# Expert weights loaded in runs of 4 KB, with the features of x permuted to match

## The chip, the cores and the metric

The kernel runs on one core of a Trainium2 chip. The metric is the device time of one execution in microseconds; of several runs the median is taken.

## What is computed

Two blocks of two layers each act on 256 tokens of 1024 features. The change lies in the second block, whose layer is a mixer of three kinds of attention, then a norm, a grouped mixture of experts, and a norm again:

```python
for l in range(DEPTH):
    ...
    h = layer_norm(DEEPNORM_ALPHA * h + mix, ln1_g[l], ln1_b[l])
    ffn = grouped_moe(h.reshape(b * seq, d), router_w, router_bias,
                      exp_w_gate[l], exp_w_up[l], exp_w_down[l]).reshape(b, seq, d)
    h = layer_norm(DEEPNORM_ALPHA * h + ffn, ln2_g[l], ln2_b[l])
```

In `grouped_moe` a router picks two of 16 experts for each token. An expert is `silu(h @ w_gate) * (h @ w_up)`, times the token's gate, then `@ w_down`. `w_gate` and `w_up` are 1024 x 512 per expert, `w_down` is 512 x 1024, all float32.

## The kernel before

Every weight comes from HBM by SP's queue, in units of at most 1 MB (2048 float32 per partition on 128 partitions). Four rings of SBUF hold them: `raw` with three slots for the projections, and for the experts also `raw_more` (three) and `raw_deep` (six), so that twelve units can be loaded in advance. The projections of both blocks are split into a high and a low part by ACT and DVE and multiplied three times (L1932, L2104); expert weights are used as loaded, in float32.

Expert weights make 96 units per layer (`expert_weights`, L564): for expert e, units 0 to 3 are gate and up, each by two halves of 512 rows x 512 columns, and units 4 and 5 are down, each all 512 rows of one half of the columns. SP's program (L685 to L691) loads gate and up of expert e, then down of expert e - 1; each load first waits until the slot's earlier unit has been read (L679), then issues one DMA (L680). A unit is put into SBUF as

```python
src.rearrange("(k p) n -> p k n", p=P)
```

so partition p holds rows p, 128 + p, 256 + p and 384 + p, each a run of 512 float32 or 2 KB.

PE's order of the experts is written out by hand in `gathered_experts` (L2312). The chosen tokens, at most 64 per expert, are gathered by a product with a selection (L2250, `gather`). For each expert e PE does the first half of gate and up, scatters expert e - 2 (L2296), turns expert e - 1 (L2284, L2286), does the second half of gate and up, gathers a part of the tokens of the group after (L2250, not for the last four experts), and does down of expert e - 1. Gate and up, and the two halves of down, run as `side_by_side` (L2254, matmuls in L2265): it awaits both units, then multiplies chunk by chunk, alternately with each unit, on the two halves of the array's columns. ACT takes `silu` (L1027) and the results (L1032), DVE the product (L1817).

Ahead of the experts DVE's `layer_norm` (L1541) writes x, the normalized tokens, in its last pass (L1561), two instructions of 128 x 1024, one per 128 tokens. PE then turns x (L2123), the router's logits are made of the turned x and `rw` (L2226), and the gather reads x as its stationary operand, 128 features at a time. After the last scatter DVE forms `ALPHA * x + y` into `cen` (L1837), again two instructions of 128 x 1024, `y` being the four PSUM banks of `mp`, and `layer_norm` follows on `cen`. In DVE's program `lk(ins)` links an instruction to the next: it counts a semaphore up and DVE waits for it.

The router's weights are loaded once, by one DMA of POOL's queue (L739), in a list of small loads that all count on `params2_in`; DVE waits for the whole count at L1614, PE at L2218. Where an expert has more than 64 tokens, `every_expert` (L1847, L2339) runs in place of `gathered_experts`; this input doesn't take it.

Of the kernel before, what the change touches and what calls it, by code (L numbers as in the profile page):

```python
# [29 lines left out]
ALU = mybir.AluOpType  # L30
# [3 lines left out]
P = 128  # L34
# [200 lines left out]
def program(nc, A, out):  # L235
    with ExitStack() as top:
# [6 lines left out]
        def counted(name, per, prime=0, per2=0):  # L243
            return Count(sem(name), per, prime, per2)
# [250 lines left out]
        y_halves = counted("y_halves", 0, 0, 2 * NE)  # L495
        y_added = counted("y_added", 0, 0, NE + 1)
        x2_sum = counted("x2_sum", 0, 0, 2)
        y_taken = counted("y_taken", 0, 0, 2)

        chosen = counted("chosen", 0, 0, 1)  # L500
        chosen_sum = counted("chosen_sum", 0, 0, 1)
# [62 lines left out]
        def expert_weights(l, e, i):  # L564

            if i < 4:
                return A["exp_w_gate_2" if i % 2 == 0 else "exp_w_up_2"][l, e, 4 * P * (i // 2):4 * P * (i // 2 + 1), :]
            return A["exp_w_down_2"][l, e, :, COLS * (i - 4):COLS * (i - 3)]

        def slot(buf, n, units, cols):  # L570
            return parts_of(buf[:, n], units, cols)
# [22 lines left out]
        def early(n):  # L594

            part = raw[:, n] if n < RAW else raw_deep[:, n - RAW]
            return parts_of(part, 2, D)

        def job_width(j):
            return MQ if j < MH else DW if j < MH + 2 * DH else FW  # L600
# [24 lines left out]
        @block.sync  # L625
        def _(sp):
            sp.dma_start(ident[:, :], A["c_ident"]).then_inc(ident_in, 16)
            sp.dma_start(crows[:, :], A["c"][0].rearrange("(a p) -> a p", p=P)).then_inc(c_in, 16)

            def load_early(n):  # L630
                src, units, cols = weights(("ada", n), 0)
                sp.dma_start(early(n), src.rearrange("(k p) n -> p k n", p=P)).then_inc(early_in[n], 16)

            load_early(0)
            sp.dma_start(x[:, :, :], A["x"].rearrange("b (t p) d -> p (b t) d", p=P)).then_inc(x_in, 16)
            for n in range(1, 2 * ADA):
                load_early(n)
            def load_group(item, l, g):
                src, units, cols = weights(item, l)
                sp.dma_start(slot(raw, g % RAW, units, cols),  # L640
                             src.rearrange("(k p) n -> p k n", p=P)).then_inc(landed[g % RAW].sem, 16)

            for g, item in enumerate(RING1[0:2]):
                sp.wait_ge(*raw_read[g % RAW].at(0, g // RAW))
                load_group(item, 0, g)
            load_early(2 * ADA)
            for name, tile in (("c_freq", freq[:, :]), ("c_mask", mask[:, :]),
                               ("c_count", count[:, :, :].rearrange("p a t -> p (a t)")),
                               ("c_order", order[:, :, :].rearrange("p a n -> p (a n)")),
                               ("c_lam", lamc[:, :, :].rearrange("p l n -> p (l n)"))):  # L650
                sp.dma_start(tile, A[name]).then_inc(consts_in, 16)
            for l in range(LAYERS):
                for g, item in enumerate(RING1):
                    if l == 0 and g < 2:
                        continue

                    sp.wait_ge(*raw_read[g % RAW].at(l, g // RAW))
                    if item == ("split", 2 * WIN_COLS.index(0)):

                        sp.sem_inc(column_0, 1)  # L660
                    if item[0] == "ada" and item[1] >= 6 * ADA:

                        sp.sem_inc(column_0, 1)
                        if l < LAYERS - 1:
                            load_group(item, l, g)
                        else:
                            sp.sem_inc(landed[g % RAW].sem, 16)
                    else:
                        load_group(item, l, g)
            for l in range(LAYERS):  # L670
                def load(n, src, units, cols):
                    part, there, read, before = ring2(n)
                    if n == S2_MOE + RAW:

                        sp.wait_ge(*oa_ready.at2(l, 1))
                    if n == S2_MOE + 2 * RAW:

                        sp.wait_ge(*w_used.at2(l, S2_MOE))
                    sp.wait_ge(*read.at2(l, before))  # L679
                    sp.dma_start(parts_of(part, units, cols), src.rearrange("(k p) n -> p k n", p=P)).then_inc(there.sem, 16)  # L680

                for s in range(S2_MOE):
                    src, units, cols = weights2(s, l)
                    load(s, src, units, cols)
                for e in range(NE + 1):  # L685
                    if e < NE:
                        for i in range(4):
                            load(unit_at(e, i), expert_weights(l, e, i), 4, COLS)
                    if e:
                        for i in range(4, 6):  # L690
                            load(unit_at(e - 1, i), expert_weights(l, e - 1, i), 4, COLS)  # L691

            sp.wait_ge(*h_ready.at2(LAYERS, 0))
            sp.dma_start(out.rearrange("b (t p) d -> p (b t) d", p=P), x[:, :, :]).then_inc(out_done, 16)
            sp.wait_ge(out_done, 16)

        @block.gpsimd
        def _(pool):
# [37 lines left out]
                                 (subg[:, l, :], A["diff_subln_g_2"]), (fbias[:, l, :], A["fox_f_bias_2"])):  # L736
                    pool.dma_start(dst, src[l].partition_broadcast(P)).then_inc(params2_in, 16)
            pool.wait_ge(rw_zero, 1)
            pool.dma_start(rw[:, :, 0:NE], A["router_w_2"].rearrange("(k p) n -> p k n", p=P)).then_inc(params2_in, 16)  # L739
            pool.dma_start(fold[:, :], A["c_fold"]).then_inc(params2_in, 16)  # L740
            pool.dma_start(rbias[:, :], A["router_bias_2"].partition_broadcast(P)).then_inc(params2_in, 16)
            for l in range(LAYERS):
# [8 lines left out]

        PARAMS = 16 * LAYERS * 6
        STAGE = 16 * LAYERS * 5
        PARAMS2 = 16 * (LAYERS * 8 + 6)

        @block.scalar
        def _(act):
# [322 lines left out]
        def _(dve):  # L1080
# [457 lines left out]
                lk(dve.tensor_scalar(rt[:, 0:n], rt[:, 0:n], -0.5, 1.5, ALU.mult, ALU.add))  # L1538
                lk(dve.tensor_tensor(rr[:, 0:n], rr[:, 0:n], rt[:, 0:n], ALU.mult))

            def layer_norm(src, roots, rows, lk):  # L1541

                for t in range(NT):
                    for h in range(2):
# [13 lines left out]
                lk(ins)  # L1558
                reciprocal_root(NT, roots, lk)
                for t in range(NT):  # L1560
                    dve.scalar_tensor_tensor(out=x[:, t, :], in0=cen[:, t, :], scalar=rr[:, t:t + 1], in1=lnw[:, 1, :],  # L1561
                                             op0=ALU.mult, op1=ALU.add).then_inc(h_ready.sem, 1)

            def lk0(ins):
                link(ins, base2)
# [5 lines left out]
            for l in range(LAYERS):  # L1571
# [154 lines left out]
                for s in range(S2_OUT, S2_MOE):  # L1726
                    if s + 2 < S2_MOE:
                        split2(s + 2, l)
                    if s % 2 == (S2_OUT + 1) % 2:
# [5 lines left out]
                        dve.scalar_tensor_tensor(out=xs, in0=xs, scalar=ALPHA, in1=gp[:, q % 2, :, :], op0=ALU.mult, op1=ALU.add).then_inc(x2_sum.sem, 1)  # L1735
                        dve.wait_ge(*x2_sum.at2(l, n + 1))
                        dve.sem_inc(pair_free[q % 2].sem, 2)
                layer_norm(x, rs2_ready.at2(l, 3), lnw_in.at2(l, 32), lk)
                for b in (0, 2):

                    dve.wait_ge(*tr_done.at2(l, X2_H + b + 1))
# [77 lines left out]
                def gathered_experts():  # L1819
# [14 lines left out]

                    dve.wait_ge(*y_done.at2(l, 1))
                    for t in range(NT):
                        dve.scalar_tensor_tensor(out=cen[:, t, :], in0=x[:, t, :], scalar=ALPHA,  # L1837
                                                 in1=mp[:, 2 * t:2 * t + 2, :].rearrange("p a n -> p (a n)"), op0=ALU.mult, op1=ALU.add).then_inc(y_taken.sem, 1)
                    dve.wait_ge(*y_taken.at2(l, 2))

                    dve.sem_inc(ab2_ready.sem, NE)
                    dve.sem_inc(y_halves.sem, 2 * NE)
                    dve.sem_inc(y_added.sem, NE + 1)
                    dve.sem_inc(v_moe, NE)
                    dve.sem_inc(flag_seen, 1)

                def every_expert():  # L1847

                    dve.tensor_scalar(cen[:, :, :], x[:, :, :], ALPHA, None, ALU.mult).then_inc(flag_seen, 1)
                    dve.wait_ge(flag_seen, l + 1)  # L1850
                    dve.sem_inc(y_added.sem, 1)
                    with dve.Fori(0, NE) as e:

                        dve.wait_ge(*silu2_done.at2(l, e + 1))
                        for t in range(NT):
                            ins = dve.scalar_tensor_tensor(out=ab2[:, t, :], in0=gp[:, 1, t, :], scalar=dg[:, t, bass.ds(e, 1)],
                                                           in1=sg2[:, t, :], op0=ALU.mult, op1=ALU.mult)
                            if t == 0:
                                ins.then_inc(v_moe, 1)
                                dve.wait_ge(v_moe, l * NE + (e + 1))  # L1860
                        ins.then_inc(ab2_ready.sem, 1)

                        dve.wait_ge(*down_done.at2(l, e + 1))
# [3 lines left out]
                        dve.wait_ge(*y_halves.at2(l, e * 2 + 2))  # L1867
                        dve.sem_inc(y_added.sem, 1)

                    for c, n in ((pick_ready, NE // GROUP), (xg_dve, NE - 2), (ax_ready, NE), (place_ready, NE), (y_taken, 2)):  # L1870
                        dve.sem_inc(c.sem, n)

                dve.wait_ge(*flag_ready.at2(l, 1))
# [13 lines left out]
        def _(pe):  # L1887
# [202 lines left out]
            for l in range(LAYERS):  # L2090
# [183 lines left out]
                def down(e):  # L2274

                    pe.wait_ge(*ag_ready.at2(l, e + 1))
                    side_by_side(e, 4, ag.rearrange("p (c n) -> p c n", c=4), 0, 0, (0, 1), bank_y, True, True)

                def turn_gathered(e):

# [58 lines left out]
                def every_expert():  # L2339
                    for e in range(NE):  # L2340

                        pe.wait_ge(*y_added.at2(l, e + 1))
                        for i in range(6):
# [9 lines left out]
                            w = parts_of(part, 4, COLS)  # L2353
                            pe.wait_ge(*there.at2(l, 16 * (before + 1)))
                            for t in range(NT):
                                for c in range(4):
                                    a = xf[:, 4 * (i // 2) + c, P * t:P * (t + 1)] if i < 4 else abt[:, c // 2, T * (c % 2) + P * t:T * (c % 2) + P * (t + 1)]
                                    mm = pe.matmul(gp[:, i % 2, t, :], a, w[:, c, :], start=c == 0 and i // 2 != 1, stop=c == 3 and i // 2 != 0)
# [44 lines left out]
```

## Time and profile before

| | us |
|---|---|
| median of 3 runs | 1941.11 |
| lowest and highest run | 1937.12, 1943.25 |
| profiled execution, its own time | 1939.04 |
| profiled execution, span from the first to the last instruction | 1937.2 |
| PE, DVE, ACT busy | 1631.6, 944.8, 616.9 |

PE is TensorE's matmuls, PEld its weight loads, DVE is VectorE, ACT ScalarE, POOL GpSimd, SP SyncE, and SPq the queue in which SP issues DMAs. A row of the timeline has the start, the time, the engine, line, operation, output and inputs, the number of instructions, and in brackets the idle time just before and what ended it. In a row of groups, busy time and mean of one instruction stand behind the first bar, idle time and what ended it behind the second. A DMA share is the mean busy share of the core's 16 DMA engines as recorded; it reads up to about 1.05. The chain is the sequence of work and waits, followed back from the last instruction.

The span falls into the first block (up to about 985 us) and the two layers of the second; their expert stages lie from about 1209 to 1453 us and from about 1676 to 1921 us.

### The profile page before, as it was taken

The numbers are of one execution on the slowest core, as the hardware profiler recorded it, in microseconds if no ns is written. First come the engines' busy times: TensorE is split into PE (matmuls) and PEld (weight loads), VectorE is DVE, ScalarE is ACT, GpSimd is POOL, SyncE is SP. The second block draws the span as 40 slices with busy tenths as digits, with TensorE's granted clock in tenths as the row PEclk, the third lists the DMA queues.
The fourth block names the chain that finished last, engine by engine and source line by source line (L and its number), as shares of the span: only waits on it lengthen the run. The fifth ranks groups of instructions, "written<-read, shape, count | busy, mean of one in ns | idle before, by whom it ended". The sixth has DMA issues, their size and how long they took to land.

```text
span 1937.2 us, 19165 instructions
## 1 busy us (share of the span) xinstructions
PE 1631.6 (84%) x7639; PEld 1132.3 (58%) x7639; DVE 944.8 (49%) x1394; ACT 616.9 (32%) x871; POOL 29.5 (2%) x59
## 2 busy tenths in 40 slices
PE   2879786999797977999979785999987796799995
PEld 2657675778676766777758664433326675433331
DVE  5886566744478656644464764111107575311112
ACT  2335524333333543433334551111114372111111
POOL 2000000000000000000020000000000000000000
PEclk9989998999988989999989887999998887799998
DMA  8674345845567534564464116999994404599995
GB/s 324 242 277 153 109 162 196 293 140 186 194 241 240 172 123 138 183 202 146 166 198 126 66 38 223 357 386 387 387 371 138 162 1 165 201 386 386 386 387 194
DMA packets 199020, 427.66 MB, mean 221 GB/s; under 512 B 8056, under 2 KB 16432, under 8 KB 198928
## 3 DMA queue, kind: packets, MB, share of 16 engines
q1 hardware_dynamic: 195344, 417.43, 61.3%
q0 software_dynamic: 3360, 8.87, 1.6%
q8 instruction: 65, 1.06, 0.2%
q14 instruction: 27, 0.22, 0.0%
q10 hardware_dynamic: 224, 0.07, 0.0%
HBM read 425.30 MB, written 1.05 MB: 220 GB/s over the span
## 4 chain that ended last, share of the span: by engine, by line
PE 38%; SPq 13%; DVE 7%; ACT 2%; issue 2%; DMA 2%; DVEq 0%; ACTq 0%
SPq L680 13%; PE gp L1932 10%; PE gp L2104 8%; PE gp L2265 8%; PE gp L2250 2%; DMA raw_deep<-in_exp_w_down 1%; PE mp L2296 1%; PE mp L2123 1%; PE mp L2162 1%; PE mp L2173 1%; PE mp L2172 1%; PE mp L2181 1%; DVE stats L1545 1%; DVE x L1561 1%; PE mp L2194 0%
## 5 line engine op out<-in xcount | busy, mean ns | idle before, releaser
L1197 DVE TENSOR_TENSOR wlo<-raw,whi 128x2048 fp32r<-128x2048 f32 (+1 forms) x132 | 289.7, 2194 | 274.6 <-ACT whi L779 268.0
L779 ACT ACTIVATE whi<-raw 128x2048 fp32r<-128x2048 f32 (+1 forms) x132 | 242.0, 1835 | 398.7 <-PE gp L1932 280.2
L1932 PE MATMUL gp<-whi,xt_hi 128*128 128x512 f32 (+1 forms) x800 | 319.0, 399 | 46.0 <-DVEq L1507 21.4
L1932 PE MATMUL gp<-whi,xt_lo 128*128 128x512 f32 (+1 forms) x800 | 312.5, 391 | 0.0
L1932 PE MATMUL gp<-wlo,xt_hi 128*128 128x512 f32 (+1 forms) x800 | 311.8, 390 | 0.0
L1932 PEld LDWEIGHTS gp<-whi,xt_hi 128*128 128x128 f32 x800 | 155.2, 194 | 89.3 <-issue 38.7
L1932 PEld LDWEIGHTS gp<-whi,xt_lo 128*128 128x128 f32 x800 | 154.5, 193 | 31.1
L1932 PEld LDWEIGHTS gp<-wlo,xt_hi 128*128 128x128 f32 x800 | 155.3, 194 | 29.0 <-issue 0.2
L1803 DVE TENSOR_SCALAR pr<-slots,key,dg 128x128 f32<-128x128 f32 x64 | 19.3, 344 | 260.3 <-PE gp L2286 260.3
L1107 DVE SCALAR_TENSOR_TENSOR acc<-raw,cact,acc 128x1024 f32<-128x1024 f32 x69 | 88.5, 1282 | 1.8 <-DMA raw<-in_w_ada 0.4
L1124 DVE TENSOR_TENSOR wlo<-raw,whi 128x2048 fp32r<-128x2048 f32 (+3 forms) x36 | 68.3, 1907 | 41.3 <-ACT whi L922 40.7
L2104 PE MATMUL gp<-whi,xt_hi 128*128 128x512 f32 (+1 forms) x224 | 84.3, 376 | 0.0
L2104 PE MATMUL gp<-whi,xt_lo 128*128 128x512 f32 (+1 forms) x224 | 83.6, 373 | 0.0
L2104 PE MATMUL gp<-wlo,xt_hi 128*128 128x512 f32 (+1 forms) x224 | 83.6, 373 | 0.0
L1817 DVE TENSOR_TENSOR pr<-pr,gp 64x512 f32<-64x512 f32 x32 | 21.7, 678 | 125.5 <-ACT pr L1027 125.5
L1932 PE MATMUL gp<-whi,at_hi 128*128 128x512 f32 x176 | 70.8, 402 | 4.7 <-DVEq L1507 4.7
L2250 PE MATMUL gp<-pr,x 128*128 128x256 f32 x256 | 65.7, 406 | 6.7 <-DVE pr L1795 6.7
L1932 PE MATMUL gp<-wlo,at_hi 128*128 128x512 f32 x176 | 70.3, 399 | 0.0
L1932 PE MATMUL gp<-whi,at_lo 128*128 128x512 f32 x176 | 70.3, 399 | 0.0
L922 ACT ACTIVATE whi<-raw 128x2048 fp32r<-128x2048 f32 (+3 forms) x36 | 57.6, 1603 | 36.7 <-PE gp L2104 31.2
L1021 ACT ACTIVATE cgc<-gp 128x256 f32<-128x256 f32 x32 | 12.3, 384 | 178.4 <-PE gp L2286 178.4
L2265 PE MATMUL gp<-raw_deep,pr 128*64 128x512 f32 x288 | 65.8, 599 | 3.9 <-DMA raw_deep<-in_exp_w_down 2.4
(379 smaller groups left out, 2458.7 us busy)
## 6 DMA issues: line engine op xcount, KB each, us to landing
raw<-in_w_in SPq DMA_DIRECT2D x60, 1024.0 KB, 5.7
raw<-in_w_ada SPq DMA_DIRECT2D x42, 1024.0 KB, 5.3
raw_deep<-in_exp_w_down SPq DMA_DIRECT2D x36, 1024.0 KB, 14.2
raw_deep<-in_exp_w_gate SPq DMA_DIRECT2D x30, 1024.0 KB, 14.2
raw_deep<-in_exp_w_up SPq DMA_DIRECT2D x30, 1024.0 KB, 14.3
raw<-in_w_gate SPq DMA_DIRECT2D x20, 1024.0 KB, 5.2
raw<-in_w_up SPq DMA_DIRECT2D x20, 1024.0 KB, 5.2
raw<-in_w_down SPq DMA_DIRECT2D x20, 1024.0 KB, 5.0
```

The costliest lines, as they stand in the source:

```text
L680: sp.dma_start(parts_of(part, units, cols), src.rearrange("(k p) n -> p k n", p=P)).then_inc(there.sem, 16)
L779: act.activation(slot(whi, s % SPLIT, units, cols), slot(raw, g % RAW, units, cols), ACT.Copy).then_inc(hi_done.sem, 1)
L922: act.activation(slot(whi, s % SPLIT, units, cols), parts_of(part, units, cols), ACT.Copy).then_inc(hi_done.sem, 1)
L1107: ins = dve.scalar_tensor_tensor(out=a, in0=w[:, k, :], scalar=c, in1=a, op0=ALU.mult, op1=ALU.add)
L1124: dve.tensor_tensor(slot(wlo, s % SPLIT, units, cols), parts_of(part, units, cols), slot(whi, s % SPLIT, units, cols).bitcast(F32), ALU.su ...
L1197: dve.tensor_tensor(slot(wlo, s % SPLIT, units, cols), slot(raw, g % RAW, units, cols), slot(whi, s % SPLIT, units, cols).bitcast(F32), AL ...
L1545: ins = dve.bn_stats(stats[:, t, 6 * h:6 * h + 6], src[:, t, COLS * h:COLS * (h + 1)])
L1817: dve.tensor_tensor(ax, gx, bank_gu[0:CAP, :], ALU.mult).then_inc(ax_ready.sem, 1)
L1932: mm = pe.matmul(gp[:, q % 2, t, 0:wide], a[:, chunk, ts], w[:, unit, c0:c0 + wide], start=first and n == 0 and m == 0, stop=last and n == ...
L2104: mm = pe.matmul(gp[:, q % 2, t, 0:cols], a[:, chunk0 + unit, ts], w[:, unit, :], start=first and unit == 0 and m == 0, stop=last and unit ...
L2250: mm = pe.matmul(bank[:, GROUP * CAP * k:GROUP * CAP * (k + 1)], x[:, t, P * c:P * (c + 1)], pick[:, t, :], start=t == 0, stop=t == 1)
L2265: mm = pe.matmul(bank[columns, :], a[:, chunk0 + c, column0:column0 + CAP], w[:, c, :], start=first and c == 0, stop=last and c == 3)
```

## The change

Down is cut by rows instead of columns: a unit is 256 rows x 1024 columns, so each partition holds two rows of 4 KB. Of gate and up a partition now holds two neighbouring rows (2p and 2p + 1 of each 256), which lie together in HBM as 4 KB:

```diff
             if i < 4:
-                return A["exp_w_gate_2" if i % 2 == 0 else "exp_w_up_2"][l, e, 4 * P * (i // 2):4 * P * (i // 2 + 1), :]
-            return A["exp_w_down_2"][l, e, :, COLS * (i - 4):COLS * (i - 3)]
+                rows = A["exp_w_gate_2" if i % 2 == 0 else "exp_w_up_2"][l, e, 4 * P * (i // 2):4 * P * (i // 2 + 1), :]
+                return rows.rearrange("(k p j) n -> p k (j n)", p=P, j=2)
+            return A["exp_w_down_2"][l, e, 2 * P * (i - 4):2 * P * (i - 3), :].rearrange("(k p) n -> p k n", p=P)
...
-                    sp.dma_start(parts_of(part, units, cols), src.rearrange("(k p) n -> p k n", p=P)).then_inc(there.sem, 16)
+                    sp.dma_start(parts_of(part, units, cols), src).then_inc(there.sem, 16)
```

Chunk 2k + j of the contraction now stands for features 256k + 2p + j. The norm ahead of the experts writes x in that order, half a row (one j) at a time, and the sum behind the experts puts the features back, while `y` and `cen` keep the natural order:

```diff
+        def by_pairs(row, j):
+            return row.rearrange("q (k p j) -> q k p j", p=P, j=2)[:, :, :, j]
+        def in_pairs(row, j):
+            return row.rearrange("q (k j p) -> q k j p", p=P, j=2)[:, :, j, :]
...
+                    if paired:
+                        for j in range(2):
+                            ins = dve.scalar_tensor_tensor(out=in_pairs(x[:, t, :], j), in0=by_pairs(cen[:, t, :], j), scalar=rr[:, t:t + 1],
+                                                           in1=by_pairs(lnw[:, 1, :], j), op0=ALU.mult, op1=ALU.add)
+                            if j == 0:
+                                lk(ins)
+                        ins.then_inc(h_ready.sem, 1)
...
-                layer_norm(x, rs2_ready.at2(l, 3), lnw_in.at2(l, 32), lk)
+                layer_norm(x, rs2_ready.at2(l, 3), lnw_in.at2(l, 32), lk, True)
...
                     for t in range(NT):
-                        dve.scalar_tensor_tensor(out=cen[:, t, :], in0=x[:, t, :], scalar=ALPHA,
-                                                 in1=mp[:, 2 * t:2 * t + 2, :].rearrange("p a n -> p (a n)"), op0=ALU.mult, op1=ALU.add).then_inc(y_taken.sem, 1)
-                    dve.wait_ge(*y_taken.at2(l, 2))
+                        y = mp[:, 2 * t:2 * t + 2, :].rearrange("p a n -> p (a n)")
+                        for j in range(2):
+                            ins = dve.scalar_tensor_tensor(out=by_pairs(cen[:, t, :], j), in0=in_pairs(x[:, t, :], j), scalar=ALPHA,
+                                                           in1=by_pairs(y, j), op0=ALU.mult, op1=ALU.add)
+                            ins.then_inc(y_taken.sem, 1)
+                    dve.wait_ge(*y_taken.at2(l, 4))
```

PE's down takes the two units one after the other, each with two chunks of the contraction, for both halves of the columns; the router's weights come in the same order of features, by four DMAs:

```diff
-                    side_by_side(e, 4, ag.rearrange("p (c n) -> p c n", c=4), 0, 0, (0, 1), bank_y, True, True)
+                    for i in range(4, 6):
+                        part, there, read, before = ring2(unit_at(e, i))
+                        pe.wait_ge(*there.at2(l, 16 * (before + 1)))
+                        w = parts_of(part, 2, D)
+                        for c in range(2):
+                            chunk = 2 * (i - 4) + c
+                            for n in range(2):
+                                mm = pe.matmul(bank_y[CAP * n:CAP * (n + 1), :], ag[:, CAP * chunk:CAP * (chunk + 1)], w[:, c, COLS * n:COLS * (n + 1)],
+                                               start=chunk == 0, stop=chunk == 3)
+                        mm.then_inc(read.sem, 1)
...
-            pool.dma_start(rw[:, :, 0:NE], A["router_w_2"].rearrange("(k p) n -> p k n", p=P)).then_inc(params2_in, 16)
+            for k in range(KD // 2):
+                pool.dma_start(rw[:, 2 * k:2 * k + 2, 0:NE],
+                               A["router_w_2"][2 * P * k:2 * P * (k + 1), :].rearrange("(p j) n -> p j n", j=2)).then_inc(params2_in, 16)
```

`every_expert`, which this input doesn't run, is changed to the same layout, and the counts of `params2_in`, `y_taken` and `v_moe` follow.

## Rows read from the trace of the kernel before

**Rows 1.** the page, part 1: the PE row (busy, share of the span, instructions).

```profile
PE 1631.6 (84%) x7639; PEld 1132.3 (58%) x7639; DVE 944.8 (49%) x1394; ACT 616.9 (32%) x871; POOL 29.5 (2%) x59
```

**Rows 2.** the page, part 2: DMA share in tenths and GB/s in 40 slices.

```profile
DMA  8674345845567534564464116999994404599995
GB/s 324 242 277 153 109 162 196 293 140 186 194 241 240 172 123 138 183 202 146 166 198 126 66 38 223 357 386 387 387 371 138 162 1 165 201 386 386 386 387 194
```

**Rows 3.** the page, part 4: the chain that ended last, by line.

```profile
SPq L680 13%; PE gp L1932 10%; PE gp L2104 8%; PE gp L2265 8%; PE gp L2250 2%; DMA raw_deep<-in_exp_w_down 1%; PE mp L2296 1%; PE mp L2123 1%; PE mp L2162 1%; PE mp L2173 1%; PE mp L2172 1%; PE mp L2181 1%; DVE stats L1545 1%; DVE x L1561 1%; PE mp L2194 0%
```

**Rows 4.** the chain in order of time (start, us, what), first expert stage.

```profile
1288.65 3.59 PE gp L2265 x15
1292.26 2.50 SPq L680
...
1424.68 14.14 DMA raw_deep<-in_exp_w_down
1438.96 3.68 PE gp L2265 x16
...
1453.21 2.36 DVE cen L1837 x2
```

**Rows 5.** windows: length, busy us PE to POOL, PEclk, DMA share, GB/s.

```profile
24.00:30.00 6.00, 0.17 (x1) 0.20 (x2) 5.35 (x10) 2.39 (x3) 0.00 (x0) 1.00 1.03 412
30.00:36.00 6.00, 6.00 (x30) 6.00 (x29) 5.65 (x5) 0.00 (x0) 0.00 (x0) 1.00 1.03 397
...
1300.00:1360.00 60.00, 60.00 (x280) 23.45 (x278) 9.20 (x24) 7.39 (x16) 0.00 (x0) 1.00 1.05 387
```

**Rows 6.** DMA packets in 25 to 30 us, then in 1300 to 1400 us.

```profile
DMA packets 532, 2.05 MB, mean 410 GB/s; under 512 B 31, under 2 KB 31, under 8 KB 532
...
DMA packets 19434, 38.67 MB, mean 387 GB/s; under 512 B 589, under 2 KB 589, under 8 KB 19428
```

**Rows 7.** timeline of PE, 1398 to 1440 us: L2265 after waits for DMA.

```profile
1406.48 3.65 PE L2265 MATMUL gp<-raw_deep,pr 128*64 128x512 f32 x16 [0.23 <-DMA raw_deep<-in_exp_w_down]
1411.91 3.65 PE L2265 MATMUL gp<-raw_deep,xg_odd 128*64 128x512 f32 x16 [1.77 <-DMA raw_deep<-in_exp_w_up]
...
1422.75 0.62 PE L2265 MATMUL gp<-raw,pr 128*64 128x512 f32 x1 [0.93 <-DMA raw_more<-in_exp_w_down]
...
1428.17 3.65 PE L2265 MATMUL gp<-raw_more,xg_odd 128*64 128x512 f32 x16 [1.77 <-DMA raw_more<-in_exp_w_up]
...
1438.96 1.51 PE L2265 MATMUL gp<-raw_deep,pr 128*64 128x512 f32 x6 [0.88 <-DMA raw_deep<-in_exp_w_down]
```

**Rows 8.** timeline of PE, 1195 to 1245 us: one expert apart.

```profile
1222.27 3.65 PE L2265 MATMUL gp<-raw_deep,xg_even 128*64 128x512 f32 x16
...
1237.47 3.65 PE L2265 MATMUL gp<-raw,xg_even 128*64 128x512 f32 x16
```

**Rows 9.** timeline, 1168 to 1184 us: norm ahead of the experts.

```profile
1177.94 0.16 DVE L1539 TENSOR_TENSOR rr<-rr,rt 128x2 f32<-128x2 f32 x1
1178.14 2.48 DVE L1561 SCALAR_TENSOR_TENSOR x<-cen,rr,lnw 128x1024 f32<-128x1024 f32 x2
...
1180.67 3.68 PE L2123 MATMUL mp<-ident,x 128*128 128x128 f32 x16 [10.45 <-DVE x L1561]
```

**Rows 10.** DVE groups by form (busy, mean ns, idle before).

```profile
L1561 DVE SCALAR_TENSOR_TENSOR x<-cen,rr,lnw 128x1024 f32<-128x1024 f32 x10 | 12.4, 1282 | 0.2
...
L1582 DVE TENSOR_TENSOR xt_lo<-mp,xt_hi 128x512 fp32r<-128x512 f32 x16 | 10.8, 690 | 6.9 <-ACT xt_hi L928 6.8
...
L1837 DVE SCALAR_TENSOR_TENSOR cen<-x,mp 128x1024 f32<-128x1024 f32 x4 | 4.7, 1218 | 27.4 <-PE mp L2296 27.4
...
L1716 DVE SCALAR_TENSOR_TENSOR cen<-od,nlam,cen 128x512 f32<-128x512 f32 x2 | 1.5, 752 | 0.1
```

**Rows 11.** timeline of POOL, then of DVE, start of the second block.

```profile
999.47 0.90 POOL L739 DMA_DIRECT2D rw<-in_router_w  x1
...
1013.53 0.48 DVE L1615 COPY cgc<-cg 128x640 f32<-128x640 f32 x1
```

More of the change, by code:

```diff
@@ L497, in program @@
         x2_sum = counted("x2_sum", 0, 0, 2)
-        y_taken = counted("y_taken", 0, 0, 2)
+        y_taken = counted("y_taken", 0, 0, 4)
         chosen = counted("chosen", 0, 0, 1)
@@ L670, in _, with load @@
             for l in range(LAYERS):
-                def load(n, src, units, cols):
+                def load(n, src):
                     part, there, read, before = ring2(n)
+                    units, cols = src.shape[1:]
                     if n == S2_MOE + RAW:
@@ L679, in load @@
                     sp.wait_ge(*read.at2(l, before))
-                    sp.dma_start(parts_of(part, units, cols), src.rearrange("(k p) n -> p k n", p=P)).then_inc(there.sem, 16)
+                    sp.dma_start(parts_of(part, units, cols), src).then_inc(there.sem, 16)
                 for s in range(S2_MOE):
                     src, units, cols = weights2(s, l)
-                    load(s, src, units, cols)
+                    load(s, src.rearrange("(k p) n -> p k n", p=P))
                 for e in range(NE + 1):
@@ L687, in _ @@
                         for i in range(4):
-                            load(unit_at(e, i), expert_weights(l, e, i), 4, COLS)
+                            load(unit_at(e, i), expert_weights(l, e, i))
                     if e:
                         for i in range(4, 6):
-                            load(unit_at(e - 1, i), expert_weights(l, e - 1, i), 4, COLS)
+                            load(unit_at(e - 1, i), expert_weights(l, e - 1, i))
             sp.wait_ge(*h_ready.at2(LAYERS, 0))
@@ L753, in program @@
         STAGE = 16 * LAYERS * 5
-        PARAMS2 = 16 * (LAYERS * 8 + 6)
+        PARAMS2 = 16 * (LAYERS * 8 + 5 + KD // 2)
         @block.scalar
@@ L1539, in reciprocal_root, with layer_norm @@
                 lk(dve.tensor_tensor(rr[:, 0:n], rr[:, 0:n], rt[:, 0:n], ALU.mult))
-            def layer_norm(src, roots, rows, lk):
+            def layer_norm(src, roots, rows, lk, paired=False):
                 for t in range(NT):
@@ L1560, in layer_norm @@
                 for t in range(NT):
-                    dve.scalar_tensor_tensor(out=x[:, t, :], in0=cen[:, t, :], scalar=rr[:, t:t + 1], in1=lnw[:, 1, :],
-                                             op0=ALU.mult, op1=ALU.add).then_inc(h_ready.sem, 1)
+                    if paired:
[5 more added lines that the diff above has]
+                        ins.then_inc(h_ready.sem, 1)
+                    else:
+                        dve.scalar_tensor_tensor(out=x[:, t, :], in0=cen[:, t, :], scalar=rr[:, t:t + 1], in1=lnw[:, 1, :],
+                                                 op0=ALU.mult, op1=ALU.add).then_inc(h_ready.sem, 1)
             def lk0(ins):
@@ L1843, in gathered_experts @@
                     dve.sem_inc(y_added.sem, NE + 1)
-                    dve.sem_inc(v_moe, NE)
+                    dve.sem_inc(v_moe, NE + 3)
                     dve.sem_inc(flag_seen, 1)
                 def every_expert():
-                    dve.tensor_scalar(cen[:, :, :], x[:, :, :], ALPHA, None, ALU.mult).then_inc(flag_seen, 1)
+                    for t in range(NT):
+                        for j in range(2):
+                            ins = dve.tensor_scalar(by_pairs(cen[:, t, :], j), in_pairs(x[:, t, :], j), ALPHA, None, ALU.mult)
+                            if (t, j) != (1, 1):
+                                ins.then_inc(v_moe, 1)
+                    ins.then_inc(flag_seen, 1)
+                    dve.wait_ge(v_moe, l * (NE + 3) + 3)
                     dve.wait_ge(flag_seen, l + 1)
@@ L1859, in every_expert @@
                                 ins.then_inc(v_moe, 1)
-                                dve.wait_ge(v_moe, l * NE + (e + 1))
+                                dve.wait_ge(v_moe, l * (NE + 3) + 3 + (e + 1))
                         ins.then_inc(ab2_ready.sem, 1)
@@ L1868, in every_expert @@
                         dve.sem_inc(y_added.sem, 1)
-                    for c, n in ((pick_ready, NE // GROUP), (xg_dve, NE - 2), (ax_ready, NE), (place_ready, NE), (y_taken, 2)):
+                    for c, n in ((pick_ready, NE // GROUP), (xg_dve, NE - 2), (ax_ready, NE), (place_ready, NE), (y_taken, 4)):
                         dve.sem_inc(c.sem, n)
@@ L2352, in every_expert @@
                             part, there, read, before = ring2(unit_at(e, i))
-                            w = parts_of(part, 4, COLS)
                             pe.wait_ge(*there.at2(l, 16 * (before + 1)))
[L2355 to L2358, printed above, removed]
+                            if i < 4:
+                                w = parts_of(part, 4, COLS)
+                                for t in range(NT):
+                                    for c in range(4):
+                                        mm = pe.matmul(gp[:, i % 2, t, :], xf[:, 4 * (i // 2) + c, P * t:P * (t + 1)], w[:, c, :],
+                                                       start=c == 0 and i < 2, stop=c == 3 and i >= 2)
+                            else:
+                                w = parts_of(part, 2, D)
+                                for t in range(NT):
+                                    for c in range(2):
+                                        for n in range(2):
+                                            mm = pe.matmul(gp[:, n, t, :], abt[:, i - 4, T * c + P * t:T * c + P * (t + 1)], w[:, c, COLS * n:COLS * (n + 1)],
+                                                           start=c == 0 and i == 4, stop=c == 1 and i == 5)
                             if i in (3, 5):
```

## The prediction

> **What bounds the kernel now.** Busy shares come first, and they point at TensorE: PE is busy for 84% of the span [rows 1]. That is a mean over stages, so the 40 slices come next [rows 2]. In two stretches, slices 27 to 29 and 36 to 39 (one per layer of the second block), the DMA rate stands flat at 386 or 387 GB/s with the share at its ceiling; nowhere else does it stay there. These are the expert stages, the only place where the edited loads run. The chain says the same: its largest entry is SPq L680 with 13% of the span, the issue of expert loads, ahead of every PE line [rows 3]. In order of time the chain runs through PE until 1292, then through some 50 issues of SPq L680, then through the landing of a down unit, and returns to PE at 1438.96 [rows 4]. So an expert stage begins bound by PE, with twelve units loaded in advance, and ends bound by the loads.
>
> How much of it is lost to loads is read from PE's own waits, not from the 13%: PE is late only where it sat idle. In the first stage these are five places, 0.23, 1.77, 0.93, 1.77 and 0.88 us, together 5.58 us [rows 7]. The second stage has the same five. Ahead of them the experts follow each other 15.20 us apart (1237.47 less 1222.27) with no such wait [rows 8].
>
> **The change part by part.**
>
> *The loads.* A 1 MB unit goes from 512 runs of 2 KB to 256 runs of 4 KB. The trace holds both kinds, each with the queue full. From 1300 to 1400 us only 2 KB runs move: 387 GB/s at a DMA share of 1.05 [rows 5, 6]. From 25 to 30 us SP moves only modulation weights, two rows of 1024 columns per partition, the very shape that the new loads have: 532 packets for 2.05 MB, of which 31 are tiny, so 4.09 KB each, at 410 GB/s; the window from 24 to 30 us has 412 with a share of 1.03 [rows 5, 6]. A unit of 1,048,576 bytes thus takes 2.709 us now and 2.557 us then.
>
> What this is worth: between the twelve advance units and the second down unit of expert 14, whose landing PE awaits at 1438.96, lie 96 - 12 - 2 = 82 units. It lands at 1424.68 + 14.14 = 1438.82 [rows 4], and 82 x 2.709 = 222.1 us back is 1216.7. At the new price it lands at 1216.7 + 82 x 2.557 = 1426.4. PE without its five waits reaches that point at 1438.96 - 5.58 = 1433.4 [rows 7]. The loads are then 7 us ahead, and PE sets the end. Break-even is (1433.4 - 1216.7) / 82 = 2.643 us, or 397 GB/s: the loads need only about 40% of the step from 387 to 410 to take all the waits away, and a faster load than that gives nothing more. If only the two down units of each six were to gain, the mean would be 2.658 us and the landing 1434.7, still within 1.3 us of PE. I take 5.58 us per layer. The ends: nothing, if the rate stays; 6.2 us, if every wait also costs PE some 0.1 us of refilling, which the gaps of the listed rows don't show. What is late next is PE itself: 15.20 us per expert against 6 x 2.557 = 15.3 us of loads, with the twelve units of lead to cover the 0.1.
>
> *The order inside down.* Each of the two units now holds half of the contraction for all columns, so PE awaits the first unit, multiplies, then awaits the second. The count of products and the pairing on the two halves of the array stay, so PE's busy time does too. In the forecast both units have landed and this is worth nothing; where loads stay late, half of down (3.65 / 2 = 1.8 us [rows 7]) runs while the second unit still comes, which takes back the last 0.88 us. The freed slot is handed back 1.8 us sooner too, and the full queue hides that.
>
> *The permuted norm, ahead of the experts.* The pass that writes x (L1561) becomes four half rows instead of two rows, with a link to itself after the first of each pair. It lies on the path: PE's transposes wait for it [rows 9]. Now: two in 2.48 us. Then: the nearest row of 512 columns, three SBUF operands, is L1716 with 752 ns [rows 10]; 4 x 0.752, two linked gaps of 0.04 (1177.94 + 0.16 to 1178.14 [rows 9]), less one overlap of 0.08 (two of 1.282 fit in 2.48), is 3.0 us: +0.53 us per layer. The source operands now step two elements; the trace has no such pass. Below: 0, if halves cost half (641 ns). Above: twice the time per element, 0.222 + 1.06 = 1.28 us each, +2.6 us. I take the plain price, since stepping past elements moves no more of them.
>
> *The result of the experts.* L1837 becomes four half rows too, reading PSUM and x. It is on the path: the chain passes from PE to it [rows 4]. Now two in 2.36 us, 1218 ns each; L1582 with 512 columns from PSUM has 690 ns [rows 10]; four overlapping by 0.08 are 2.5 us: +0.15 us per layer. Below: 0. Above, at twice the time per element: 4 x 1.22 - 0.24 = 4.6 us, +2.3 us.
>
> The Trainium skill, "SBUF — State Buffer", "Door 1: The DMA port swizzle", speaks against this price: it gives SBUF lines of 16 bytes, free with two hits each, and PSUM lines of 8 bytes, so a step of two float32 would be free in the norm and dear in the read of PSUM. By that rule the sum would hold +0.53 and +2.3 us; no row here has such a step to test it.
>
> *At no cost.* The router weights go out in four issues of POOL's queue instead of one of 0.90 us, so what follows them there (fold, bias, the norm's rows) starts up to 2.7 us later; DVE passes the wait for all of them by 1013.53, 14 us after the first issue, with work of its own ahead of it [rows 11]. If that cover went, it would be these 2.7 us once. Semaphore counts change values, not instructions. The path for overfull experts is not run.
>
> **The sum.** Per layer -5.58 + 0.53 + 0.15 = -4.9 us, for two layers -9.8 us. Against the profiled execution's own 1939.04 us (span 1937.2) that is 1929.2; the median shown, 1941.11, stands 2.1 us higher, and I predict for a median: 1931.3 us. A measurement of this kernel tells about 0.3%, 5.8 us, from no change.
>
> **The rivals.**
>
> *PSUM read at half speed.* Only L1837 pays for its step of two: +2.15 us per layer more, so -5.5 us in all, 1935.6 us, just inside what can't be told. For it: the operand is new and untested here. Against: a read of PSUM with 690 ns costs no more than the SBUF pass with 752 [rows 10]. The skill's rule above is this case. 13%.
>
> *The loads don't get faster.* 2 KB runs would be at their limit already, or the two rows of gate and up would go out as two runs. PE's waits stay but for the 0.88 us, against 0.68 us of DVE: 1940.7 us, no change. For it: the share reads full in both windows. Against: 410 against 387 at the same full share [rows 5, 6]. The Trainium skill, "DMA: Bandwidth & Descriptors", "Specifications", asks only 512 bytes for line rate, which by itself gives this case; the two windows here differ above that size. 10%.
>
> *Slower: all sixteen half-row passes are dear.* Norm and result on DVE, 16 in both layers, replace 2 x (2.48 + 2.36) = 9.7 us. At p each they cost 16p, and beyond p = (9.7 + 11.2) / 16 = 1.31 us the change loses, beyond 1.67 us by more than a measurement can miss. The first is just over twice the time per element. At twice (1.28 us) the time is 1940.7; at four times (0.222 + 2.13 = 2.35 us) it is +16.7 us, 1958 us. For it: three operands step at once in the result. Against: nothing in the trace shows DVE slowed by shape at equal columns. 9%: 4 near twice, 5 beyond.
>
> **How the numbers follow.** The forecast has 68%, with the partial gain of the loads in it, since break-even is so early. Faster by over 0.3%: 68 and half of the PSUM case, 74%. Within 0.3%: the other half, 10 and 4, 21%. Slower: 5%. The range begins at 1926.5, the profiled time less 2 x 6.2 us with DVE free, and ends at 1937.5, the PSUM case and 2 us for the spread of the runs (1937.12 to 1943.25); left out are the last two rivals, 19%.
>
> **What would show it.** Right: about 4 KB per packet in the expert stages; a rate over 397 GB/s while the queue is full, and the share falling below its ceiling late in the stage; none of the five waits of L2265 for a DMA; the chain of the stage through PE instead of SPq L680; L1561's successor at 3.0 us and L1837's at 2.5 us. Wrong: 387 GB/s still, or waits of PE for down units at the end of the stage; half-row passes over 1.2 us; a new wait of DVE at L1614 for POOL's loads.

## The result and the profile after

| | before | after |
|---|---|---|
| median us (6 runs each) | 1937.86 | 1923.54 |
| lowest to highest | 1933.95 to 1943.25 | 1920.19 to 1930.28 |
| profiled execution, span | 1937.2 | 1924.1 |

The ratio is 0.9925, with a 95% interval of 0.9902 to 0.9949: 14 us faster by the medians, 10 to 19 by the interval. 9.8 us had been forecast, 0.9949 as a ratio, at the very edge, and the time itself lies 3 us under the range given. Timed again beside the last experiments, the changed kernel gave 1923.45 us against 1938.70, 0.9923 (0.9905 to 0.9941).

The page of the changed kernel, parts 1, 2 and 4, answers to [rows 1 to 3]:

```profile
span 1924.1 us, 19176 instructions
...
PE 1626.1 (85%) x7639; PEld 1128.6 (59%) x7639; DVE 945.8 (49%) x1402; ACT 617.1 (32%) x871; POOL 31.5 (2%) x62
...
GB/s 325 232 287 154 113 153 195 289 150 197 168 246 263 153 122 162 154 218 134 184 165 152 88 3 260 309 409 409 409 364 139 155 9 132 202 409 409 409 409 149
...
PE 52%; DVE 7%; ACT 2%; issue 1%; DVEq 0%; ACTq 0%
PE gp L2294 12%; PE gp L1961 11%; PE gp L2133 8%; PE gp L2313 6%; PE gp L2279 3%; PE mp L2334 3%; PE mp L2191 1%; PE mp L2152 1%; PE mp L2202 1%; PE mp L2201 1%; PE mp L2210 1%; PE gp L2324 1%; DVE stats L1557 1%; PE gp L2322 1%; DVE wlo L1136 1%
```

The flat stretches stand at 409 GB/s instead of 387, and the issue of loads, 13% of the chain before, has left the chain: gate and up (L2294) and down (L2313) stand in its place. DVE has 8 instructions more (4 per layer), POOL 3.

The packets from 1300 to 1400 us and the window of the first expert stage (columns as in rows 5):

```profile
DMA packets 10589, 40.89 MB, mean 409 GB/s; under 512 B 620, under 2 KB 620, under 8 KB 10583
```

```profile
1300.00:1360.00 60.00, 60.00 (x278) 23.38 (x276) 9.19 (x24) 7.38 (x16) 0.00 (x0) 1.00 1.03 409
```

10589 packets carry more than 19434 did [rows 6]: without the 620 tiny ones 4.1 KB each. The share of 1.03 at 409 GB/s is that of the modulation weights at the kernel's start [rows 5].

The chain in order of time, in the first expert stage (start, us, what):

```profile
1209.16 7.09 PE gp L2294 x32
...
1389.72 3.58 PE gp L2294 x16
1393.30 3.43 PE gp L2313 x16
1396.74 3.43 PE gp L2294 x16
...
1429.10 3.58 PE gp L2294 x16
1432.68 3.46 PE gp L2313 x15
...
1446.70 2.49 DVE cen L1859 x4
1449.90 2.48 DVE stats L1557 x4
```

It runs through PE from end to end, and in neither layer's stage does PE wait for a DMA. Down of expert 14, which awaited its unit until 1438.96 [rows 4, 7], starts at 1432.68. From the first product of gate and up to the start of the sum into `cen`, which is called **the stage** below, it takes 1446.70 - 1209.16 = 237.54 us, the second layer's the same 237.54. Before, this was 1453.21 - 1208.98 = 244.23 in the first layer, with its start in the first of these rows of the chain of the kernel before, and 244.40 in the second:

```profile
1208.98 7.09 PE gp L2265 x32
...
1243.05 7.02 PE gp L2265 x32
```

The stages are shorter by 6.69 and 6.86 us. DVE's timeline shows the two added costs, each with what surrounds it:

```profile
1177.72 0.16 DVE L1551 TENSOR_TENSOR rr<-rr,rt 128x2 f32<-128x2 f32 x1
1177.92 2.99 DVE L1575 SCALAR_TENSOR_TENSOR x<-cen,rr,lnw 128x512 f32<-128x512 f32 x4
...
1446.70 2.48 DVE L1859 SCALAR_TENSOR_TENSOR cen<-x,mp 128x512 f32<-128x512 f32 x4 [12.57 <-PE mp L2334]
```

The norm's last pass went from 2.48 [rows 9] to 2.99 us, the sum from 2.36 [rows 4] to 2.48. Whole layers are compared from the statistics ahead of the experts (DVE's `bn_stats`) to those behind them: 284.66 and 284.81 us before, 278.49 and 278.26 after, together 12.7 us less. The spans differ by 13.1; of the 0.4 left, 0.2 lies ahead of the first layer's statistics and 0.2 between the two layers, where the code is the same. The part up to the second block alone took from 980 to 993 us in the profiles of this study, so parts of a layer are compared below wherever a few microseconds matter.

### The profile page after: what moved, and what is told of

Its sections match the earlier page's. It is cut to its first block, busy times and chain, and to the rows that moved or that the text cites. A ratio compares the mean times of both kernels' runs of the same rounds, so it can differ in the third digit from the quotient of the medians.

```text
span 1924.1 us, 19176 instructions
## 1 busy us (share of the span) xinstructions
PE 1626.1 (85%) x7639; PEld 1128.6 (59%) x7639; DVE 945.8 (49%) x1402; ACT 617.1 (32%) x871; POOL 31.5 (2%) x62
## 3 DMA queue, kind: packets, MB, share of 16 engines
HBM read 425.30 MB, written 1.05 MB: 222 GB/s over the span
## 4 chain that ended last, share of the span: by engine, by line
PE 52%; DVE 7%; ACT 2%; issue 1%; DVEq 0%; ACTq 0%
PE gp L2294 12%; PE gp L1961 11%; PE gp L2133 8%; PE gp L2313 6%; PE gp L2279 3%; PE mp L2334 3%; PE mp L2191 1%; PE mp L2152 1%; PE mp L2202 1%; PE mp L2201 1%; PE mp L2210 1%; PE gp L2324 1%; DVE stats L1557 1%; PE gp L2322 1%; DVE wlo L1136 1%
## 5 line engine op out<-in xcount | busy, mean ns | idle before, releaser
L2279 PEld LDWEIGHTS gp<-pr,x 128*128 128x128 f32 x256 | 48.7, 198 | 32.5 <-issue 19.5
```

Source lines behind the costliest of these rows:

```text
L2279: mm = pe.matmul(bank[:, GROUP * CAP * k:GROUP * CAP * (k + 1)], x[:, t, P * c:P * (c + 1)], pick[:, t, :], start=t == 0, stop=t == 1)
```

## The experiments

The mechanism is plain, but the size isn't: the stages gave back 6.7 and 6.9 us, while PE's recorded waits were 5.58 us in the first and 5.74 in the second (0.38, 1.77, 0.90, 1.80 and 0.89). **Theory 1:** a wait costs more than its idle time. A group of sixteen matmul records lasts 3.65 us by itself [rows 7], but in an unbroken chain the next group starts sooner, 3.43 us after it where down is followed by gate and up (from 1393.30 to 1396.74 above; in the row at 1243.05 two groups take 7.02 us, not 7.30). A wait loses this overlap. At some 0.22 us each that is 1.1 us, and 5.58 + 1.1 = 6.68, in the second layer 5.74 + 1.1 = 6.84. **Theory 2:** the waits were 5.6 us, and down's new order (one unit awaited at a time, its slot freed sooner) gave the rest.

### e1_before_fewer_bytes: the kernel before with its loads made smaller

```diff
+                    if n >= S2_MOE + DEEP:
+                        sp.dma_start(parts_of(part, units, cols)[:, 0:3, :], src[0:3 * P, :].rearrange("(k p) n -> p k n", p=P)).then_inc(there.sem, 16)
+                    else:
                         sp.dma_start(parts_of(part, units, cols), src.rearrange("(k p) n -> p k n", p=P)).then_inc(there.sem, 16)
```

> The kernel before, except that from the second turn of the ring on each expert load brings three of its four chunks of 128 rows; the fourth keeps what an earlier unit left, so the experts' results leave part of the computation out. PE's order and DVE's passes are those of before. A stage is read from the first gather product to the start of the sum into cen: 253.70 and 254.10 us before, 246.90 and 246.92 after the change. A unit then takes about 0.75 x 2.71 = 2.03 us and no load is late. Theory 1 (each of the five waits costs its idle time and, beside that, the overlap of a matmul with the next one, some 0.2 us): 246.6 to 247.2 us in both layers, about 14 us off the whole. Theory 2 (the waits cost the recorded 5.58 us, and the rest of the gain comes from down's new order): 248.1 us and more in both layers, about 11 us off the whole.

From gather to sum it is 247.35 and 247.33 us, between the two theories but near the first. The whole, timed once, is 1926.99 us, 9.8 less than the median of 1936.76 timed beside it, and 12.0 less by the spans of the two profiles: one time doesn't tell the 14 and 11 us of the theories apart. The first gather is a poor start, too: PE's clock is granted at 0.50 there (1.2 GHz, the lower level) and rises on the way to the first gate and up, which takes 9.76 us in this profile and 9.36 after the change. From the first product of gate and up on, where the clock is full, the chain gives

```profile
1210.31 7.09 PE gp L2268 x32
...
1447.90 2.36 DVE cen L1840 x2
```

237.59 us, and 237.58 in the second layer: within 0.05 us of the changed kernel, with PE's order and down of before. Theory 2 would have it at 238.6 or more. The waits alone were worth the whole gain of the stage. `e1` runs the products of the kernel before in the same order, so its starts show the price of each wait. Around the first two waits of [rows 7] it has

```profile
1403.92 3.65 PE L2268 MATMUL gp<-raw_deep,xg_odd 128*64 128x512 f32 x16
1407.41 3.60 PE L2268 MATMUL gp<-raw_deep,pr 128*64 128x512 f32 x16
1410.84 3.60 PE L2268 MATMUL gp<-raw_deep,xg_odd 128*64 128x512 f32 x16
```

3.49 and 3.43 us from start to start, where the kernel before has 3.88 (its first group starts at 1402.60) and 5.43: 0.39 and 2.00 us more, for idle times of 0.23 and 1.77. With the other three, read in the same way, 1.10, 1.98 and 1.05 for 0.93, 1.77 and 0.88, that is 6.52 of the 6.64 us by which the two stages differ. So each wait, of down too, costs about 0.2 us beside its idle time.

### e2_down_awaits_both: the changed kernel with down's waits as before

```diff
                     for i in range(4, 6):
                         part, there, read, before = ring2(unit_at(e, i))
                         pe.wait_ge(*there.at2(l, 16 * (before + 1)))
+                    for i in range(4, 6):
+                        part, there, read, before = ring2(unit_at(e, i))
                         w = parts_of(part, 2, D)
```

> The changed kernel, except that down awaits both of its units ahead of its first product, as before. Theory 1: nothing changes, since both have landed by then: stages of 246.9 us. Theory 2 (part of the gain comes from awaiting one unit at a time): stages of 248.1 us or more, 2.4 us or more on the whole.

```profile
1207.36 7.09 PE gp L2294 x32
...
1444.89 2.49 DVE cen L1859 x4
```

Its stages are 237.53 and 237.54 us (246.80 and 246.90 from the gather), its one time 1924.02 us: nothing. Awaiting one unit at a time is worth nothing once the loads are early, and theory 2 falls from this side too. (The slot freed sooner stays in `e2`; `e1` above and `e5` below, which have down as before, do without it.)

### e3_runs_2kb: the changed kernel with 2 KB runs

```diff
-                return rows.rearrange("(k p j) n -> p k (j n)", p=P, j=2)
-            return A["exp_w_down_2"][l, e, 2 * P * (i - 4):2 * P * (i - 3), :].rearrange("(k p) n -> p k n", p=P)
+                return rows.rearrange("(k p j) n -> p j k n", p=P, j=2)
+            return A["exp_w_down_2"][l, e, 2 * P * (i - 4):2 * P * (i - 3), :].rearrange("(k p) (h n) -> p h k n", p=P, h=2)
...
```

The lines not shown let PE take the chunks by their new places.

> The changed kernel with one part undone: the same rows on the same partitions, but each expert load brings them in 512 runs of 2 KB (half rows of down, single rows of gate and up), so the permuted norm, the sum by pairs and down's order stay. If the length of the runs is the cause: 387 GB/s in full stretches, the five kinds of waits of PE back, stages of about 253.7 - 0.9 = 252.8 us (the 0.9 from down's new order) and the whole 0.7 us per layer of DVE above that, so within 2 us of the kernel before. If the order of rows or of down is the cause: 409 GB/s or stages near 247 us, as with the change.

1939.83 us, ratio 1.0022 (1.0011 to 1.0033): the gain is gone, and slightly more. The stages are 244.63 and 244.71 us, the first from these rows:

```profile
1200.39 7.09 PE gp L2297 x32
...
1445.02 2.49 DVE cen L1862 x4
```

So the length of the runs is the cause; neither the order of the rows in HBM and SBUF nor down's order is. Why longer runs move faster, no run here shows. What I missed is the 0.9 us that down's order was to take back. PE's timeline shows where it went:

```profile
1403.27 3.65 PE L2297 MATMUL gp<-raw_deep,xg_odd 128*64 128x512 f32 x16 [2.17 <-DMA raw_deep<-in_exp_w_up]
...
1419.54 5.21 PE L2297 MATMUL gp<-raw_more,xg_odd 128*64 128x512 f32 x16 [2.92 <-DMA raw_more<-in_exp_w_up]
...
1427.35 3.65 PE L2297 MATMUL gp<-raw_deep,xg_odd 128*64 128x512 f32 x16
```

Down's three waits are indeed gone, but gate and up now wait longer, 2.17 and 2.92 us instead of 1.77 twice. After the longer one the same products take 5.21 instead of 3.65 us. The windows of this stretch (rate and share as before, the column ahead of them is the granted clock) say why:

```profile
1416.60:1419.50 2.90, 0.02 (x2) 0.00 (x0) 0.00 (x0) 0.60 (x1) 0.00 (x0) 0.96 1.05 386
1419.50:1421.00 1.50, 1.46 (x4) 0.59 (x6) 0.00 (x0) 0.00 (x0) 0.00 (x0) 0.50 1.05 388
1421.00:1422.50 1.50, 1.50 (x6) 0.54 (x4) 0.00 (x0) 0.00 (x0) 0.00 (x0) 0.50 1.05 388
1422.50:1424.70 2.20, 2.20 (x12) 0.49 (x8) 0.00 (x0) 0.00 (x0) 0.00 (x0) 0.95 1.05 384
```

Behind an idle time of 2.92 us the clock was granted at 0.50, 1.2 GHz, for about 3 us. Behind waits of 1.77 us and 2.17 us it stayed at 1.00. (The second layer has the same: 2.91 us idle, then 0.50 and 5.17 us; behind 2.30 it stayed at 1.00.) The stage is 7.09 us longer than that of the change: 2.17 + 2.92 of waits, 5.21 - 3.65 = 1.56 by the clock, and 0.44 left, 0.22 for each wait. (Norm and sum add 1.3 us in both layers. The two layers come to 1.4 us over the kernel before; the interval says 2 to 6. What the rest is, this study doesn't show.)

### e4_down_only, e5_gate_up_only: one part of the change alone

`e4` keeps down's rows and order, with gate and up, x, the sum and the router's load as before; `e5` keeps gate and up with the permutation, and takes down back. Of both edits the lines on the loads are shown:

```diff
 # e4
-                return rows.rearrange("(k p j) n -> p k (j n)", p=P, j=2)
+                return rows.rearrange("(k p) n -> p k n", p=P)
...
 # e5
-            return A["exp_w_down_2"][l, e, 2 * P * (i - 4):2 * P * (i - 3), :].rearrange("(k p) n -> p k n", p=P)
+            return A["exp_w_down_2"][l, e, :, COLS * (i - 4):COLS * (i - 3)].rearrange("(k p) n -> p k n", p=P)
...
```

> Only down in the new form: by 256 rows x 1024 columns in 4 KB runs, one unit awaited at a time; gate and up in 2 KB runs, x and cen in natural order, two whole-row passes each. Six units take 4 x 2.709 + 2 x 2.564 = 15.96 us, 2.661 each. Theory (break-even near 2.64 us, each wait 0.2 us dearer than its idle time): a few short waits late in the stage, 0.5 to 1.5 us beyond the 237.5 us of the changed kernel, against 0.6 us per layer less of DVE; so within 2 us of the changed kernel, ratio to the kernel before 0.992 to 0.995. Rival (the loads must all be in 4 KB runs to help): 242 us and more, ratio above 0.996.

> Only gate and up in the new form, with x permuted as in the change; down by columns in 2 KB runs, both units awaited. Six units take 4 x 2.564 + 2 x 2.709 = 15.67 us, 2.612 each, under the break-even of 2.64: no wait of PE for a DMA, 237.5 us as in the changed kernel, the same time as that within 1 us. Rival (the gain grows with the rate all the way): half a microsecond or more per layer is missing.

> The changed kernel once more, timed beside the next three on one chip. From the first product of gate and up to the start of the sum into cen: 237.5 us in both layers; ratio to the kernel before near 0.993.

All three were timed on one chip: `e4` 1926.29 us, ratio 0.9937 (0.9918 to 0.9955); `e5` 1925.61, 0.9935 (0.9922 to 0.9948); the change 1923.45, 0.9923 (0.9905 to 0.9941). The times don't tell them apart; the stages do. The window from 1300 to 1360 us of `e4`, then the only wait of PE for a DMA in its first stage:

```profile
1300.00:1360.00 60.00, 60.00 (x280) 23.37 (x276) 8.49 (x23) 7.40 (x16) 0.00 (x0) 1.00 1.04 393
...
1419.70 3.65 PE L2289 MATMUL gp<-raw_more,xg_odd 128*64 128x512 f32 x16 [1.51 <-DMA raw_more<-in_exp_w_up]
```

and the same window of `e5`:

```profile
1300.00:1360.00 60.00, 60.00 (x279) 22.94 (x277) 9.18 (x24) 6.81 (x15) 0.00 (x0) 1.00 1.03 402
```

At 393 GB/s one wait is left and the stage is 239.35 us: 237.54 + 1.51 + 0.22 = 239.27, 0.3 us more than I allowed. At 402 GB/s there is none, and the stage is 237.58. The gain stops between the two, around the 397 GB/s worked out ahead, and 409 gives nothing more than 402. `e4` gets some three quarters of the stage's gain, (244.23 - 239.35) / 6.69, with no permutation at all.

### e6_pe_steps: x in natural order, PE steps through it

Norm and sum are whole rows again, and PE reads every second column of x in the gather and in the turn for the router. The line of the gather:

```diff
-pe.matmul(bank[:, GROUP * CAP * k:GROUP * CAP * (k + 1)], x[:, t, P * c:P * (c + 1)], pick[:, t, :],
+pe.matmul(bank[:, GROUP * CAP * k:GROUP * CAP * (k + 1)], x[:, t, 2 * P * part + k:2 * P * (part + 1):2], pick[:, t, :],
```

> The changed kernel, but x keeps its natural order: the norm and the sum into cen are two whole rows again, and PE reads x by every second column where it gathers tokens and where it turns x for the router. If a step of two elements costs PE nothing in its weight loads: stages of 246.9 us, the norm 0.51 us and the sum 0.13 us per layer shorter, about 1.3 us under the changed kernel. If stepping slows a weight load from 190 to 380 ns: the 128 loads of the gather show it, and where products of 256 columns (0.24 us apart) no longer cover them, up to 64 x 0.14 = 9 us per layer more.

> The kernel with x in natural order and PE stepping through it, timed. By its profile the two layers take 278.43 and 278.14 us from statistics to statistics, the changed kernel 278.49 and 278.26: the same time as the changed kernel within 1 us, though DVE's two passes are 0.63 us shorter, because the clock rises some 0.4 us later after the first gather. If that was chance of one profile: 1.3 us faster than the changed kernel.

Stepping is nearly free for PE. The gather's weight loads in groups by form:

```profile
L2279 PEld LDWEIGHTS gp<-pr,x 128*128 128x128 f32 x256 | 50.8, 207 | 31.4 <-issue 19.5 <-DVE pr L1815 6.9
```

207 ns each against 198 after the change. These means take in the loads at half clock at the start of a stage (the changed kernel's second profile has 203); the 96 later ones of each stage, at full clock, have a mean of 196 ns in both profiles of `e6`, and of 189 in both of the changed kernel. The stage is 237.70 us. Norm and sum are back at their old times, yet the whole gains little: the two layers take 278.43 and 278.14 us, in the second profile 278.16 and 278.08, against 278.49 and 278.26. Timed it is 1926.33 us, 0.9931 (0.9909 to 0.9953), not told apart from the change. From the first gather to gate and up it takes 9.51 to 9.78 us, against 9.36 and 9.38 in the changed kernel's first profile; `e1`, which doesn't step, has 9.76 and 9.75. In that stretch the clock rises from 0.50 to full, and the moment varies: in the second profile of the changed kernel it came so late that the stretch took 10.91 us, and PE ran at half clock for all of this window:

```profile
1203.00:1209.00 6.00, 5.67 (x13) 4.54 (x14) 0.97 (x3) 0.00 (x0) 0.00 (x0) 0.50 0.00 0
```

So the expected 1.3 us are in DVE's rows, but smaller than what the clock does right behind them. No version here beats the change by what can be measured.

## Why the prediction was right and wrong

*What bounds.* Right. PE sets the end of the stage, the five waits of each layer are gone, and the chain has PE where it had the issue of loads.

*The rate.* Right: 410 forecast from a 5 us window at the kernel's start, 409 measured; 4.1 KB per packet. The break-even of 397 GB/s was bracketed by `e4` (393, one wait) and `e5` (402, none). I had asked for the share to fall late in the stage; it stayed near 1.03 until about 1430, where the next layer's first loads take over, since at 6 x 2.56 = 15.4 us the loads are as busy as PE at 15.20. Their lead of twelve units carries them, not a surplus of speed.

*The gain.* This is the step that failed: "I take 5.58 us per layer". It measured 6.69 and 6.86, over the upper end of 6.2 too. The term was the idle time in front of five groups; each wait costs some 0.2 us beside it, because a group no longer runs into the one ahead. (A small part is a reading: the second stage has the same five places, but 5.74 us.) From down to gate and up it was 1411.91 - 1406.48 = 5.43 us and 1428.17 - 1422.75 = 5.42 [rows 7], after the change 3.44: 2.0 us lost for an idle time of 1.77, twice. I had this effect in the upper end, at 0.1 us each, and said that the listed rows don't show it; the starts in those rows did, held against an unbroken pair of groups in the same trace, 7.02 us. `e1` and `e2` show that nothing else is needed: the old order without late loads takes 237.59 us, the new order with the old waits 237.53.

*The added work.* Right: +0.53 forecast for the norm, +0.51 measured; +0.15 for the sum, +0.12. The doubled price per element never came: L1859 steps by two in PSUM and in its output, and takes 684 ns for 512 columns, against 690 for L1582 [rows 10]. The norm's L1575 steps by two in `cen` and `lnw`, and takes 750 ns, against 752 for L1716. The prediction has "three operands step at once in the result"; only these two do, since `in_pairs` reads x in runs of 128. The Trainium skill ("SBUF — State Buffer", "Door 1: The DMA port swizzle") says of PSUM's lines of 8 bytes that access which isn't contiguous slows matmuls; the prediction carried this over to DVE's read of PSUM, and the 684 ns show nothing of it. The four router loads take POOL 2.83 us instead of 0.90, with no wait of DVE behind them.

*The rivals.* Neither of the dear passes came. The loads did get faster, and above 512 bytes: 2 KB runs give 387 GB/s with all else as after the change (`e3`), so the 512 bytes for line rate in the Trainium skill's "DMA: Bandwidth & Descriptors", "Specifications", are not the end of it here. My price for that rival, no change, is 2 to 6 us short by `e3`, for the clock took back what down's order gave.

*The time.* By the traces the two layers gave 12.7 us where 9.8 were summed. Of these 2.9 the mis-sized term is (6.69 - 5.58) + (6.86 - 5.58) = 2.4; most of the rest lies between the first gather and gate and up, where the clock rises: 9.36 and 9.38 us, before 9.47 and 9.70. That part varies by itself: in the changed kernel's second profile it took 10.91 and 9.64, and the two layers gave 10.9 us with the same stages of 237.54. A second step failed beside the term, the base: the forecast stood on 1941.11 us, the median of three runs; over 6 to 13 runs the kernel before has medians of 1936.8 to 1938.7. That moved the base by 3 us, as much as the term did, and both went the same way. Neither alone takes the forecast out of its range (1931.3 - 2.9 = 1928.4, or 1937.86 - 9.8 = 1928.1 us); together they give 1925.1. The 1.6 us left to 1923.54 lie within the spread of the runs.

## What to carry to other kernels

Where a wait for a load sits in a chain of pipelined products, count the idle time and the lost overlap: compare the distance of two groups' starts across the wait with that in an unbroken stretch. A load that just loses against the engine needs only a few per cent: work out the break-even rate from the landing that ends the stage, and look for a stretch of the same trace that already moves data in the new shape. When both are nearly as fast, measure the stage and not the whole, since the rest of the kernel scatters by more.

## What was not expected of the hardware

- An idle time of 2.92 us of PE was followed by about 3 us at half clock and cost 1.56 us more; 1.77, 2.17 and 2.30 us were not.
- At the start of an expert stage the clock's rise from 0.50 to full moved the first 32 gather products: 8.68 and 10.23 us in two profiles of the same kernel.
- Steps of two float32 cost DVE nothing here, in SBUF (750 ns against 752) or PSUM (684 against 690), and TensorE's weight load 7 ns at full clock (196 against 189).
